# Reordering the first weight slabs and the quarters of the first shift and scale at the start of an eight-core diffusion-step kernel

## The chip, the cores and the metric

One Trainium2 chip, all 8 cores, one launch. Each core computes its own 128 tokens; no core waits for another. The metric is the device time in microseconds of the slowest core; lower is better.

## The reference, cut to what matters

```python
def trunk_layer(x, cond, w_mod, b_mod, norm_pre, norm_post, ffn_w_in, ffn_w_out, ...):
    mod = (jax.nn.silu(cond) @ w_mod + b_mod)[:, None, :]
    sh1, sc1, g1, sh2, sc2, g2, sh3, sc3, g3 = jnp.split(mod, N_MOD, axis=-1)
    h = rms_norm(x, norm_pre[0]) * (1.0 + sc1) + sh1
    x = x + 0.5 * g1 * rms_norm(swiglu(h, ffn_w_in[0], ffn_w_out[0]), norm_post[0])
    ...
```

D_MODEL is 1024, D_FF 2816, 512 tokens stand beside each core's weights in the first feed-forward part, everything is fp32. Only the first three lines matter here: the first shift and scale (`sh1`, `sc1`), `h`, and its product with the first columns of `ffn_w_in`.

## The kernel before, in words

Weights are read as slabs of 512 KB (128 partitions x 1024 fp32). TensorE multiplies in a mode that wants each fp32 number as a high and a low part, so a weight slab becomes two tiles, `W_hi` (a copy by ScalarE, in `advance_to`) and `W_lo` (the rest, by VectorE in `first_low` for the first six slabs, by GpSimd from the seventh on). The activation `h` is likewise `Hhi` (ScalarE, `h1_parts`) and `Hlo` (VectorE, `h1_low`), in 8 tiles k = 0..7 of 128 channels by 512 tokens. A finished product is three matmuls for each k: high by high, high by low, low by high.

**The beginning.** `h` can't be made before `sh1` and `sc1` are known, and these are a product of SiLU(cond) with 16 slabs of `w_mod`. The kernel does this in four **quarters** q = 0..3, each good for the two tiles k = 2q and 2q+1. A quarter is a chain:

- SyncE issues four copies of 512 KB each into `EM` (`early_pieces`, L352 to L362; `EM` has two pairs of buffers, so quarters 2 and 3 wait for the products of quarters 0 and 1, `early_used`).
- TensorE multiplies them in two halves v = 0, 1 of 16 small matmuls (`early_product`, L475 to L486; each half waits for its own two copies).
- ScalarE copies the result out of PSUM (`early_copy`, L889 to L894).
- TensorE turns it into columns with 8 matmuls (`early_sum`, L488 to L493).
- VectorE adds the bias and forms the scale (`early_modulation`, L1181 to L1193), makes `H32` for k = 2q and 2q+1 (L1239), and after ScalarE's `Hhi` makes `Hlo` (L1223).

**The six first slabs** of `ffn_w_in` (called slabs 0 to 5 here, banks 0, 2, 1, 3, 4, 5) are loaded among these quarters, by SyncE, in one queue: quarter 0, slabs 0 to 3, quarter 1, slabs 4 and 5, quarter 2, quarter 3 (L364 to L367). TensorE works on them as tiles of `h` come free: `first_slabs(ns, ks)` (L496 to L509) issues the three matmuls for each slab in ns and each k in ks, and waits for `h1_lo` of that k and, at k = 0, for the slab's `W_lo`. I call the six matmuls of one slab and one pair of tiles a **unit**; there are 6 slabs x 4 pairs = 24 units. The order of units, products and sums is written out by hand (L522 to L549), and so are ScalarE's order (L901 to L914) and VectorE's order of `first_low` and `h1_low` (L1235 to L1248). Each engine works strictly in its order.

`keep_warm(n)` (L513) issues n matmuls of 128x128 on constants whose result nobody reads; they stand where TensorE would otherwise have nothing to do.

From unit 24 on the kernel goes through the rest of `ffn_w_in`, `ffn_w_out`, the mixers and the second feed-forward part. None of that is touched.

Of the kernel before, what the change touches and what calls it, by code (L numbers as in the profile page):

```python
# [4 lines left out]
P = 128  # L5
# [97 lines left out]
def part_slot(n):  # L103

    return n if n < FIRST else n % PARTS
# [7 lines left out]
def mixer_kernel(nc, xT, slabs, z_slabs, vecs, const, tables, state_in, y, state_out):  # L113
    top = [(nc.sbuf_base + 31) // 32 * 32]

    def place(name, shape, dtype, at=None):
        size = mybir.dt.size(dtype)
        for n in shape[1:]:
            size *= n
        if at is None:  # L120
            at = top[0]
            top[0] = (at + size + 31) // 32 * 32
        return nc.alloc_sbuf_tensor_at(name, shape, dtype, offset=at)
# [30 lines left out]
    mean_d = place("mean_d", [P, P], fp32)  # L154
# [125 lines left out]
    B = [nc.alloc_psum_tensor(f"B{n}", [P, WIDE], fp32) for n in range(8)]  # L280
# [3 lines left out]
    def sem(name):  # L284
        if name not in sems:
            sems[name] = nc.alloc_semaphore(name)
        return sems[name]
# [6 lines left out]
    def landed(i):  # L294
        s, before, _ = SLOTS[i]
        return slab_in[s], 16 * (before + 1)
# [4 lines left out]
    def split_done(i):  # L301

        if i in PART:
            n = PART[i] + 1 - LOWS["out0A"]
            return (sem("w_lo_vector"), n) if n > 0 else (w_lo, PART[i] + 1)
        return sem("w2_lo"), PART2[i] + 1
# [38 lines left out]
    @block.sync  # L345
    def _(sp):
        sp.dma_start(VEC[:, :], vecs).then_inc(sem("vec_in"), 16)
        for n in range(4):
            sp.dma_start(X[:, 2 * n:2 * n + 2, :], xT[:, 2 * n:2 * n + 2, :]).then_inc(sem(f"x_in{n}"), 16)


        def early_pieces(q):  # L352

            for v in (0, 1):
                if q >= 2:
                    sp.wait_ge(sem("early_used"), 2 * (q - 2) + v + 1)
                first = 4 * (2 * v + q // 2)
                src = slabs[first:first + 4].rearrange("a p n -> p a n")
                for kk in range(2):
                    at = kk * WIDE + q % 2 * QUARTER  # L360
                    sp.dma_start(EM[2 * (q % 2) + v][:, kk::2, :], src[:, :, at:at + QUARTER])\  # L361
                        .then_inc(sem(f"early_in{2 * q + v}"), 16)  # L362

        for q, first in enumerate(((0, 1, 2, 3), (4, 5), (), ())):  # L364
            early_pieces(q)
            for n in first:
                sp.dma_start(RAWS[n][:, :], slabs[EARLY + n]).then_inc(slab_in[n], 16)  # L367
        common = RING
        for i, (stage, n) in list(enumerate(ORDER))[RING:]:
            s, _, last = SLOTS[i]  # L370

            if last is not None and (last in PART or last in PART2):
                sp.wait_ge(*split_done(last))
            elif last is not None and last in USED:
                sp.wait_ge(slab_used, USED[last])
            elif last is not None:
                sp.wait_ge(mod_used, MODS.index(last) - EARLY + 1)
            if i == MID_TAKEN:

                sp.wait_ge(slab_used, USED[AT["out0A", FT - 1]])  # L380
            if i == AT["z", 0]:

                sp.wait_ge(slab_used, USED[AT["out0B", FT - 1]])
                sp.dma_start(TAB[:, :], tables[:, 0:T_LEVEL]).then_inc(sem("tab_in"), 16)
                sp.dma_start(S0[:, :, :, :], state_in).then_inc(sem("state_in"), 16)
            if i == AT["z", 4]:
                sp.wait_ge(sem("h2_aff"), 4)
                sp.dma_start(LVL[:, :, :], tables[:, T_LEVEL:T_END].rearrange("p (a b) -> p a b", b=P))\
                    .then_inc(sem("level_in"), 16)
            if stage in LOADED_ALONE:  # L390
                src = z_slabs[n]
            else:
                src = slabs[common]
                common += 1
            sp.dma_start(RAWS[s][:, :], src).then_inc(slab_in[s], 16)
        sp.wait_ge(sem("s_out"), 2 * NH)
        sp.dma_start(state_out, SOUT[:, :, :, :]).then_inc(sem("stored"), 16)
        for b in range(2):
            cols = slice(b * WIDE, (b + 1) * WIDE)
            sp.wait_ge(sem("y_final"), b + 1)  # L400
            sp.dma_start(y[:, cols], YO[:, cols]).then_inc(sem("stored"), 16)
        sp.wait_ge(sem("stored"), 48)
# [14 lines left out]
    def _(pe):  # L417
        mm = nc.tensor.matmul

        def ready(i):  # L420

            if i in PART or i in PART2:
                pe.wait_ge(*split_done(i))
            else:
                pe.wait_ge(*landed(i))
# [62 lines left out]
        def early_sum(q):  # L488

            pe.wait_ge(sem("early_copied"), q + 1)  # L490
            for a in range(4):
                m = mm(B[7 - q % 2][:, a:a + 1], ACC[:, q % 2, a * P:(a + 1) * P], ones[:, :], start=True, stop=True)
            m.then_inc(sem("early_sum"), 1)  # L493


        def first_slabs(ns, ks):  # L496

            for n in ns:
                i = AT["in0", n]
                out = B[FIRST_BANKS[n]][:, :]  # L500
                if ks[0] == 0:
                    ready(i)
                for k in ks:
                    pe.wait_ge(sem("h1_lo"), k + 1)
                    wh, wl = parts(i, k)
                    mm(out, wh, Hhi[:, k, :], start=k == 0, stop=False)  # L506
                    mm(out, wh, Hlo[:, k, :], start=False, stop=False)
                    m = mm(out, wl, Hhi[:, k, :], start=False, stop=k == KT - 1)
                if ks[-1] == KT - 1:  # L509
                    m.then_inc(slab_used, 1)  # L510

        pe.wait_ge(sem("ones_set"), 1)
        def keep_warm(count):  # L513

            for n in range(count):
                mm(B[6][:, 0:P], mean_d[:, :], mean_d[:, :], start=True, stop=True)

        keep_warm(WARM)
        for n in range(4):
# [8 lines left out]
        pe.wait_ge(sem("ones_set"), 3)  # L528
        early_sum(0)
        keep_warm(13)  # L530
        first_slabs((0, 1), (0, 1))
        early_product(1)
        first_slabs((2,), (0, 1))
        early_sum(1)
        first_slabs((3,), (0, 1))
        pe.wait_ge(sem("x_std"), 1)
        first_slabs((4, 5), (0, 1))
        first_slabs((0, 1), (2, 3))
        early_product(2)
        first_slabs((2,), (2, 3))  # L540
        early_sum(2)
        first_slabs((3, 4, 5), (2, 3))
        first_slabs((0, 1), (4, 5))
        early_product(3)
        first_slabs((2,), (4, 5))
        early_sum(3)
        first_slabs((3, 4, 5), (4, 5))
        first_slabs(range(FIRST), (6, 7))
        pe.wait_ge(sem("early_mv"), 4)  # L549
        pe.wait_ge(sem("pick_set"), 1)  # L550
# [149 lines left out]
        for h in range(NH):  # L700
# [5 lines left out]
            for d, tiles in ((1, ((0, 1), (1, 2), (2, 3))), (0, ((3, 3),))):  # L706
                for e, (slot, t) in enumerate(tiles):
                    m = mm(B[d][:, h * P:(h + 1) * P], KWT[h % 2][:, slot, :], VT[:, t, h * P:(h + 1) * P],
                           start=e == 0, stop=e == len(tiles) - 1)
# [39 lines left out]
        for h in range(NH):  # L749
# [11 lines left out]
           start=True, stop=True).then_inc(sem("o_stat"), 1)  # L761
# [99 lines left out]
    def _(act):  # L861
# [3 lines left out]
        def advance_to(last):  # L865

            while split[0] < last:
                n = split[0]
                split[0] += 1
                act.wait_ge(*landed(SPLIT[n]))  # L870
                if n >= FIRST:
                    act.wait_ge(slab_used, USED[SPLIT[part_before(n)]])
                A(Whi[part_slot(n)][:, :], raw(SPLIT[n])[:, :], ACT.Copy).then_inc(sem("w_hi"), 1)  # L873
# [15 lines left out]
        def early_copy(q):  # L889

            act.wait_ge(sem("early_used"), 2 * q + 2)
            if q >= 2:
                act.wait_ge(sem("early_sum"), q - 1)
            A(ACC[:, q % 2, :], B[7 - q % 2][:, :], ACT.Copy).then_inc(sem("early_copied"), 1)  # L894

        def h1_parts(k):

            act.wait_ge(sem("h1_t"), k + 1)
            A(Hhi[:, k, :], H32[:, k, :], ACT.Identity, bias=MVf[:, k:k + 1]).then_inc(sem("h1_hi"), 1)
# [2 lines left out]
        advance_to(2)  # L902
        h1_parts(0)
        h1_parts(1)
        advance_to(4)
        early_copy(1)
        advance_to(6)
        h1_parts(2)
        h1_parts(3)
        early_copy(2)  # L910
        h1_parts(4)
        h1_parts(5)
# [217 lines left out]
    def _(dve):  # L1130
# [102 lines left out]
                .then_inc(sem("x_pair"), 1)  # L1233
        dve.wait_ge(sem("x_std"), 1)
        link(V.reciprocal(RR0[:, :, :], RR0[:, :, :]))  # L1235
        for q, lows in enumerate((((0,), (1,), (2, 3, 4)), ((5,), (), ()), ((), (), ()), ((), (), ()))):
            early_modulation(q)
            for k in (2 * q, 2 * q + 1):
                V.scalar_tensor_tensor(H32[:, k, :], X[:, k, :], AV[:, 0, k:k + 1], RR0[:, 0, :], ALU.mult, ALU.mult)\  # L1239
                    .then_inc(sem("h1_t"), 1)  # L1240
            for n in lows[0]:
                first_low(n)
            h1_low(2 * q)
            for n in lows[1]:
                first_low(n)
            h1_low(2 * q + 1)
            for n in lows[2]:
                first_low(n)  # L1248
# [473 lines left out]
```

## Time and profile before

| what | value |
|---|---|
| device time, median of 3 runs | 709.25 us (706.43 to 709.4) |
| profiled execution, its own time | 708.37 us |
| span of its slowest core (core 7), first to last instruction | 706.5 us |
| spans of the 8 cores | 703.2 to 706.5 us |
| PE busy | 685.1 us, 97% of the span |
| DVE, ACT, POOL busy | 64%, 42%, 14% |
| DMA | 154.15 MB, mean 218 GB/s |

PE is TensorE's matmul, DVE VectorE, ACT ScalarE, POOL GpSimd, SP SyncE. The row of the page that cuts the span in 40 slices of 17.7 us shows PE at 7 tenths in the first slice and 9 in nearly all others. All times in the trace are in us from the start of the span of the core that the row belongs to.

### The profile page before, as it was taken

What the parts mean: (1) busy time and instruction counts of PE and PEld (TensorE: products, weight loads), DVE (VectorE), ACT (ScalarE), POOL (GpSimd) and SP (SyncE); (2) the same over time, 40 slices, a digit from 0 to 9 for tenths busy, and PEclk for the clock granted to TensorE, in tenths of its full rate; (3) what the DMA queues carried; (4) which work ended last, traced back from release to release, by engine and by line L of the source; (5) the groups of instructions that cost most, each with busy time, mean ns of one, the idle gap of its engine ahead of it and who ended that gap; (6) DMA issues with size and microseconds to landing.
All of it is one profiled execution on the core that took longest, in us unless ns stands there. A gap on an engine that the chain in (4) does not pass through costs nothing.

```text
span 706.5 us, 9948 instructions; the slowest of 8 cores (703.2 to 706.5 us)
## 1 busy us (share of the span) xinstructions
PE 685.1 (97%) x4070; PEld 596.4 (84%) x4070; DVE 455.2 (64%) x597; ACT 295.8 (42%) x387; POOL 99.1 (14%) x42
## 2 busy tenths in 40 slices
PE   9799999999999999899999999999999998899996
PEld 7477888788878878799999999988888996788884
DVE  2642668676666757434479755748634568998995
ACT  5333332232322322233354435423332347788874
POOL 0001463544635442000000000000000000000000
PEclk9999999999999999899999999999999999999998
DMA  8993676678677877355379548994311049699993
GB/s 242 301 304 114 181 231 240 233 247 258 215 251 223 254 243 223 112 189 180 120 225 355 201 141 268 284 350 160 122 57 60 1 149 311 238 315 340 322 340 130
DMA packets 48525, 154.15 MB, mean 218 GB/s; under 512 B 4704, under 2 KB 13152, under 8 KB 48480
## 3 DMA queue, kind: packets, MB, share of 16 engines
q1 hardware_dynamic: 48336, 153.45, 66.8%
q8 instruction: 32, 0.52, 0.3%
q14 instruction: 13, 0.11, 0.1%
q10 hardware_dynamic: 144, 0.07, 0.0%
HBM read 152.45 MB, written 1.05 MB: 217 GB/s over the span
## 4 chain that ended last, share of the span: by engine, by line
PE 90%; DVE 4%; SPq 3%; DMA 2%; ACT 1%; issue 0%; DVEq 0%; ACTq 0%
PE B L439 11%; PE B L441 11%; PE B L440 11%; PE B L447 7%; PE B L598 6%; PE B L599 6%; PE B L600 6%; PE B L783 5%; PE B L785 4%; PE B L784 4%; PE B L667 2%; PE B L666 2%; PE B L668 2%; SPq L361 2%; DMA EM<-slabs 2%; PE B L506 1%
## 5 line engine op out<-in xcount | busy, mean ns | idle before, releaser
L873 ACT ACTIVATE W_hi<-RAW 128x1024 fp32r<-128x1024 f32 x104 | 110.0, 1058 | 201.5 <-DMA RAW<-slabs 99.9
L439 PE MATMUL B<-Hhi,W_hi 128*128 128x512 f32 (+1 forms) x368 | 140.2, 381 | 0.4 <-issue 0.4
L440 PE MATMUL B<-Hlo,W_hi 128*128 128x512 f32 (+1 forms) x368 | 139.8, 380 | 0.0
L441 PE MATMUL B<-Hhi,W_lo 128*128 128x512 f32 (+1 forms) x368 | 139.8, 380 | 0.0
L410 POOL TENSOR_TENSOR W_lo<-RAW,W_hi 128x1024 fp32r<-128x1024 f32 x38 | 98.9, 2608 | 173.2 <-ACT W_hi L873 173.2
L1175 DVE SCALAR_TENSOR_TENSOR SUMS<-RAW,SILU,SUMS 128x512 f32<-128x512 f32 x98 | 112.4, 1147 | 3.0
L1255 DVE TENSOR_TENSOR W_lo<-RAW,W_hi 128x1024 fp32r<-128x1024 f32 x60 | 73.2, 1224 | 50.1 <-ACT W_hi L873 49.5
L598 PE MATMUL B<-MID,W_hi 128*128 128x256 f32 x352 | 101.7, 289 | 2.1 <-DVE W_lo L1255 2.1
L599 PE MATMUL B<-MID,W_hi 128*128 128x256 f32 x352 | 100.8, 286 | 0.0
L600 PE MATMUL B<-MID,W_lo 128*128 128x256 f32 x352 | 100.8, 286 | 0.0
L1477 DVE TENSOR_TENSOR W_lo<-RAW,W_hi 128x1024 fp32r<-128x1024 f32 x74 | 88.1, 1221 | 7.5 <-ACT W_hi L1063 5.8
L1063 ACT ACTIVATE W_hi<-RAW 128x1024 fp32r<-128x1024 f32 x74 | 77.8, 1061 | 13.4 <-PE B L785 11.3
L439 PEld LDWEIGHTS B<-Hhi,W_hi 128*128 128x128 f32 x368 | 69.2, 188 | 16.1 <-issue 3.1
L441 PEld LDWEIGHTS B<-Hhi,W_lo 128*128 128x128 f32 x368 | 69.2, 188 | 13.2
L440 PEld LDWEIGHTS B<-Hlo,W_hi 128*128 128x128 f32 x368 | 69.2, 188 | 13.0
L598 PEld LDWEIGHTS B<-MID,W_hi 128*128 128x128 f32 x352 | 68.9, 196 | 3.2 <-DVE W_lo L1255 2.2
L599 PEld LDWEIGHTS B<-MID,W_hi 128*128 128x128 f32 x352 | 68.9, 196 | 0.1
L600 PEld LDWEIGHTS B<-MID,W_lo 128*128 128x128 f32 x352 | 68.8, 195 | 0.0
L1270 DVE TENSOR_TENSOR MID<-MID,B 128x512 f32<-128x512 f32 x22 | 15.1, 686 | 69.0 <-PE B L441 62.1
L447 PEld LDWEIGHTS B<-H_A,RAW 128*128 128x128 f32 x384 | 43.3, 192 | 0.1
L447 PE MATMUL B<-H_A,RAW 128*128 128x128 f32 x384 | 43.4, 275 | 0.0
L783 PE MATMUL B<-W_hi,Nhi 128*128 128x512 f32 x88 | 35.5, 403 | 0.6 <-DVE W_lo L1477 0.5
(220 smaller groups left out, 906.8 us busy)
## 6 DMA issues: line engine op xcount, KB each, us to landing
RAW<-slabs SPq DMA_DIRECT2D x258, 512.0 KB, 6.1
EM<-slabs SPq DMA_DIRECT2D x16, 512.0 KB, 11.1
RAW<-z_slabs SPq DMA_DIRECT2D x8, 512.0 KB, 11.6
X<-xT SPq DMA_DIRECT2D x4, 512.0 KB, 9.1
TAB<-tables SPq DMA_DIRECT2D x1, 896.0 KB, 6.8
LVL<-tables SPq DMA_DIRECT2D x1, 896.0 KB, 11.5
S<-state_in SPq DMA_DIRECT2D x1, 512.0 KB, 8.3
state_out<-SOUT SPq DMA_DIRECT2D x1, 512.0 KB, 14.5
```

Source lines behind the costliest of these rows:

```text
L410: nc.gpsimd.tensor_tensor(Wlo[s][:, :], raw(SPLIT[n])[:, :], Whi[s][:, :].bitcast(fp32), ALU.subtract)\
L439: mm(out, wh, hi, start=k == 0, stop=False)
L440: mm(out, wh, lo, start=False, stop=False)
L441: m = mm(out, wl, hi, start=False, stop=k == KT - 1)
L447: m = mm(out, raw(i)[:, (first + k) * P:(first + k + 1) * P], x[k], start=k == 0, stop=k == len(x) - 1)
L598: mm(out, wh, hi, start=k == 0 and n % 2 == 0, stop=False, skip_group_check=True)
L599: mm(out, wh, lo, start=False, stop=False, skip_group_check=True)
L600: m = mm(out, wl, hi, start=False, stop=k == FT - 1, skip_group_check=True)
L873: A(Whi[part_slot(n)][:, :], raw(SPLIT[n])[:, :], ACT.Copy).then_inc(sem("w_hi"), 1)
L1063: A(W2hi[m % PARTS2][:, :], raw(SPLIT2[m])[:, :], ACT.Copy).then_inc(sem("w2_hi"), 1)
L1175: m = V.scalar_tensor_tensor(acc, w, SILU[:, k:k + 1], acc, ALU.mult, ALU.add)
L1477: V.tensor_tensor(W2lo[m % PARTS2][:, :], raw(SPLIT2[m])[:, :], W2hi[m % PARTS2][:, :].bitcast(fp32), ALU.subtract).then_inc(sem("w2_lo"), 1)
```

## The change

The slabs between quarters are moved: three slabs, not four, go ahead of quarter 1's copies; slabs 3 and 4 stand between quarters 1 and 2; slab 5 stands between quarters 2 and 3. TensorE's, ScalarE's and VectorE's orders are changed to go with it. No instruction of the real work is added or removed; on TensorE 20 constant matmuls (4 and 16) are new, and all constant matmuls now write bank 5.

```diff
-        for q, first in enumerate(((0, 1, 2, 3), (4, 5), (), ())):
+        for q, first in enumerate(((0, 1, 2), (3, 4), (5,), ())):
             early_pieces(q)
...
-                mm(B[6][:, 0:P], mean_d[:, :], mean_d[:, :], start=True, stop=True)
+                mm(B[5][:, 0:P], mean_d[:, :], mean_d[:, :], start=True, stop=True)
...
         keep_warm(13)
-        first_slabs((0, 1), (0, 1))
+        first_slabs((0, 1, 2), (0, 1))
         early_product(1)
-        first_slabs((2,), (0, 1))
+        keep_warm(4)
         early_sum(1)
+        pe.wait_ge(sem("x_std"), 1)
+        keep_warm(16)
+        first_slabs((0, 1), (2, 3))
         first_slabs((3,), (0, 1))
-        pe.wait_ge(sem("x_std"), 1)
-        first_slabs((4, 5), (0, 1))
-        first_slabs((0, 1), (2, 3))
         early_product(2)
         first_slabs((2,), (2, 3))
         early_sum(2)
-        first_slabs((3, 4, 5), (2, 3))
+        first_slabs((3,), (2, 3))
+        first_slabs((4,), (0, 1))
+        first_slabs((4,), (2, 3))
         first_slabs((0, 1), (4, 5))
         early_product(3)
         first_slabs((2,), (4, 5))
         early_sum(3)
-        first_slabs((3, 4, 5), (4, 5))
+        first_slabs((3, 4), (4, 5))
+        for ks in ((0, 1), (2, 3), (4, 5)):
+            first_slabs((5,), ks)
         first_slabs(range(FIRST), (6, 7))
...
         h1_parts(0)
         h1_parts(1)
+        advance_to(3)
+        early_copy(1)
         advance_to(4)
-        early_copy(1)
-        advance_to(6)
         h1_parts(2)
         h1_parts(3)
+        advance_to(6)
         early_copy(2)
...
-        for q, lows in enumerate((((0,), (1,), (2, 3, 4)), ((5,), (), ()), ((), (), ()), ((), (), ()))):
+        for q, lows in enumerate((((0,), (1,), (2,)), ((), (), (3, 4, 5)), ((), (), ()), ((), (), ()))):
```

`advance_to(n)` makes `W_hi` of slabs up to n - 1. In the last pair of lines each quarter has three lists of slabs: those whose `W_lo` VectorE makes ahead of `Hlo` of tile 2q, between the two, and after both.

## Rows read from the trace of the kernel before

**Rows 1.** Spans of the cores and mean granted TensorE clock
```profile
core 2: 705.2 us, clock 0.991
...
core 5: 703.9 us, clock 0.996
...
core 7: 706.5 us, clock 0.990
```
**Rows 2.** Timeline, TensorE, core 7 (start us, us, instruction, idle before)
```profile
19.19 1.07 PE L484 MATMUL B<-EM,SC 128*32 128x256 f32 x16 [0.29 <-DMA EM<-slabs]
...
21.95 3.15 PE L516 MATMUL B<-mean_d 128*128 128x128 f32 x26
26.65 0.47 PE L506 MATMUL B<-Hhi,W_hi 128*128 128x512 f32 x1 [1.54 <-DVE Hlo L1223]
...
30.63 1.07 PE L484 MATMUL B<-EM,SC 128*32 128x256 f32 x16
34.20 1.94 PE L484 MATMUL B<-EM,SC 128*32 128x256 f32 x16 [2.49 <-DMA EM<-slabs]
36.06 0.80 PE L506 MATMUL B<-Hhi,W_hi 128*128 128x512 f32 x1
...
46.48 1.93 PE L484 MATMUL B<-EM,SC 128*32 128x256 f32 x32
...
49.84 0.95 PE L492 MATMUL B<-ones,ACC 128*128 128x1 f32 x8
50.65 0.47 PE L506 MATMUL B<-Hhi,W_hi 128*128 128x512 f32 x1
...
57.67 1.93 PE L484 MATMUL B<-EM,SC 128*32 128x256 f32 x32
...
74.21 0.39 PE L439 MATMUL B<-Hhi,W_hi 128*128 128x512 f32 x1
```
**Rows 3.** Timeline, ScalarE, core 7
```profile
22.78 1.06 ACT L873 ACTIVATE W_hi<-RAW 128x1024 fp32r<-128x1024 f32 x1 [1.86 <-DMA RAW<-slabs]
...
27.77 1.06 ACT L873 ACTIVATE W_hi<-RAW 128x1024 fp32r<-128x1024 f32 x1 [0.33 <-DMA RAW<-slabs]
...
48.48 0.60 ACT L894 ACTIVATE ACC<-B 128x512 f32<-128x512 f32 x1 [6.73 <-PE B L484]
```
**Rows 4.** Timeline, VectorE, core 7
```profile
22.20 0.35 DVE L1187 TENSOR_TENSOR MV<-B,VEC 128x2 f32<-128x2 f32 x2 [1.61 <-PE B L492]
...
50.82 0.35 DVE L1187 TENSOR_TENSOR MV<-B,VEC 128x2 f32<-128x2 f32 x2 [7.38 <-PE B L492]
...
52.84 1.42 DVE L1223 SCALAR_TENSOR_TENSOR Hlo<-H,MV,Hhi 128x512 fp32r<-128x512 f32 x2
```
**Rows 5.** Timeline, SyncE, core 7: issue of slab 4, of slab 5
```profile
23.41 4.54 SPq L367 DMA_DIRECT2D RAW<-slabs  x1
...
27.99 0.43 SPq L367 DMA_DIRECT2D RAW<-slabs  x1
```
**Rows 6.** DMA view, core 7: slab 4, then slab 5 (median us to landing)
```profile
RAW<-slabs SPq DMA_DIRECT2D x1, 512.0 KB, 12.0
...
RAW<-slabs SPq DMA_DIRECT2D x1, 512.0 KB, 9.9
```
**Rows 7.** Timeline, SyncE, core 7: issue of quarter 2's last copy
```profile
33.18 1.59 SPq L361 DMA_DIRECT2D EM<-slabs  x1
```
**Rows 8.** DMA view, core 7: that copy (median us to landing)
```profile
EM<-slabs SPq DMA_DIRECT2D x1, 512.0 KB, 12.0
```
**Rows 9.** Timeline, TensorE, core 5: the products of quarters 1 (second half) and 3
```profile
33.79 1.07 PE L484 MATMUL B<-EM,SC 128*32 128x256 f32 x16 [1.78 <-DMA EM<-slabs]
...
56.21 1.93 PE L484 MATMUL B<-EM,SC 128*32 128x256 f32 x32
```
**Rows 10.** Timeline, TensorE, core 2: the same two
```profile
32.75 1.07 PE L484 MATMUL B<-EM,SC 128*32 128x256 f32 x16 [1.90 <-DMA EM<-slabs]
...
57.45 0.85 PE L484 MATMUL B<-EM,SC 128*32 128x256 f32 x12
```

## The prediction

> **What bounds the kernel now.** I read the page's busy times first: TensorE is busy 97% of the span, and the one slice in 40 where it clearly is not is the first. Then the spans of the cores [rows 1]: they lie within 3.3 us, core 7 is the slowest and has the lowest clock shown, core 5 is one of the fast ones with a higher clock. Then TensorE's timeline on core 7 [rows 2]: from the first unit at 26.65 on there is one long stop, 2.49 us ahead of the second half of quarter 1's product at 34.20, and what ended it is the landing of that quarter's last copy. Behind the stop the same 16 small matmuls take 1.94 us instead of the 1.07 of their sister at 30.63: the clock had gone from its upper level (2.4 GHz) towards the lower (1.2 GHz). From there to the last of the 24 units at 74.21 TensorE practically doesn't stop. The same passage on core 5 [rows 9] has a stop of 1.78 us and keeps its clock, on core 2 [rows 10] a stop of 1.90 us and loses it a little later. From the start of that half to quarter 3's product it is 22.42 us on core 5, 23.47 on core 7, 24.70 on core 2. So a lost clock costs 1.05 to 2.3 us here. Behind quarter 3's product the rest is almost constant: span less its start is 647.7 on core 5, 647.75 on core 2, 648.8 on core 7. Hence a microsecond saved or lost in the beginning comes out at the end one to one.
>
> **The copies.** SyncE's queue is one line of 512 KB transfers. Slab 0 lands at 22.78 and slab 3 at 27.77 [rows 3], 1.66 us each. With slab 3 behind quarter 1 instead of ahead, quarter 1's last copy should land at 34.2 - 1.66 = 32.5. Slab 4 landed at 23.41 + 12.0 = 35.4, slab 5 at 27.99 + 9.9 = 37.9 [rows 5, 6], so a slab behind a quarter lands 1.25 us after it and a second one up to 2.5 later; these two are my bounds for a slab. In the new order slab 3 takes slab 4's old place one slab earlier, about 33.8. Quarter 2's last copy landed at 33.18 + 12.0 = 45.2 [rows 7, 8]; it too has one slab fewer ahead: 43.5. Slab 5 comes behind it: 44.8, where it used to be in at 37.9. Quarter 3 has the same bytes ahead as before. SyncE's waits on `early_used` are satisfied earlier than before, and the slab that later reuses slab 5's buffer needs its low half, due near 47, about when SyncE comes to it; it is used 40 us later, so I cost this at nothing; without that cover it would be under a microsecond of SyncE's time.
>
> **TensorE, on core 7.** One unit takes 1.40 us: five units stand between 50.65 and 57.67 [rows 2].
> - Slab 2's unit moves ahead of the product, 30.6 to 31.95. Its low part is made behind tile 1's `Hlo`, over a microsecond ahead. The first half of the product follows to 32.9, the second needs a copy due at 32.5: no stop, no fall of the clock. Product done at 33.95, against 36.1.
> - Now the new cost. No unit may run until tile 2 of `h` is there, as only slabs 0 to 2 have been given their first units. From the end of a product to the bias add it is 22.20 - (19.19 + 1.07) = 1.94 us [rows 2, 4], from the add to the first `Hlo` 52.84 + 0.71 - 50.82 = 2.73 [rows 4]. Units restart at 33.95 + 4.67 = 38.6. In that stretch TensorE does the sum (0.8 us of real work) and 20 constant matmuls of 0.121 us (26 took 3.15 [rows 2]), which hide nothing and cost nothing; about 1.3 us are a bare stop. Before, units of slabs 2 to 5 filled it. This is 3.9 us without real work.
> - ScalarE: slab 3's `W_hi` (1.06 us) now stands between quarter 1's copy of PSUM and `Hhi` of tile 2. It starts near 34.6 and is done at 35.7, ahead of tile 2's need at 37.0. VectorE makes the low parts of slabs 3, 4 and 5 behind `Hlo` of tile 3; slab 3's is ready near 40.6, and TensorE wants it at 38.6 + 2.8 = 41.4. Free, with a margin of 0.8.
> - Three units from 38.6 to 42.8, then product 2; its second half wants the copy of 43.5 at 43.75. Done at 44.75, against 48.4.
> - ScalarE reaches `early_copy(2)` only behind slab 5's `W_hi`: 44.8 + 1.06 + 0.60 (the copy, [rows 3]) = 46.5. TensorE meanwhile has one unit, to 46.15. A stop of 0.35 us. Bounds: 0 (if the slab taken out from ahead saves 2.5 us) and 1.6 (if slab 5 takes the 2.5 us of [rows 5, 6]).
> - The rest: sum to 47.3, five units to 54.3, product 3 to 56.2, one unit, sum to 58.4, eleven units of 1.39 to 73.7. The same arithmetic on the kernel before, from 48.41 on, ends 0.2 us short of 74.21 plus a matmul, so I add 0.2: 73.9, against 74.4.
>
> The sum on core 7 the other way round: from 30.6 to product 2 at 46.48 there are 15.9 us, and the real work in them is two halves of a product (1.86), six units (8.4) and a sum (0.8), so 4.85 us are lost now: the stop of 2.49, the slow clock and some short stops. In their place come 3.9, 0.35 and the 0.2. **Net -0.45 us.** On core 5, which lost no clock, the same working gives +1.0, to 704.9; on core 2, which lost most, -1.2. Core 7 stays the slowest at 706.05. The profiled execution's own time was 708.37, so it would be 707.9; it lies 0.9 under the median of 709.25. Forecast: 709.25 - 0.45 = 708.8 us.
>
> **A rule against the change.** Quarter 0's second half stopped for its copies at 19.19 and slab 0 landed at 22.78 [rows 2, 3]: landings keep roughly to the order of issue. The Trainium skill, "DMA: Bandwidth & Descriptors", section "Two DMAs through the same engine are not ordered", says that nothing orders DMAs across the 16 engines. By that rule the last copy of quarter 1 need not move up by a slab at all, and the sum would be the one of the first rival.
>
> **The rivals.**
> - **The copy doesn't move (0.15).** If the depth of SyncE's queue and not the bytes ahead set its landing, it stays at 34.2. For it: slab 4 was issued at 23.41 and the issue alone took 4.54 us [rows 5], so the queue was full. Against: a full queue drains sooner with fewer bytes in it. Then the product ends at 35.1, everything shifts by 1.15, slab 5 lands at 46.5 and its stop is 0.8: core 7 ends 1.6 later than in my sum, 1.1 over before, 710.3 us. The change then doesn't do what it says.
> - **The lost clock was worth more (0.2).** The median execution's slowest core may have fallen as core 2 did, 1.2 us worse than core 7. If no core falls any more and slab 5 is in time, the gain is 0.45 + 1.2 + 0.35 = 2.0: 707.2 us. For it: two of the three runs are some 3 us over the third. Against: core 5 shows 704.9 at best after the change.
> - **ScalarE stands behind slab 5 (0.12).** The mechanism that turns it slower: `early_copy(2)` waits behind slab 5's `W_hi`. From a landing of 44.5 on core 7 every microsecond is TensorE's. If it lands at 46.0, the second-slab spacing, the stop is 1.6, +1.2 on the sum; and a bare stop of 1.9 us cost core 2 its clock, up to 2.3 more: 709.25 - 0.45 + 1.2 + 2.3 = 712.3 us, slower by 0.43%. Against: slab 5 is alone behind its quarter, as slab 4 was, which took 1.25.
>
> **How the numbers follow.** My case has 0.53. All cases but the tails lie within 0.5% (3.5 us), about what a measurement of this kernel can tell from no change: the beginning's exposed waits are simply not larger. The three runs of before spread over 3.0 us, so the medians alone can move by 1.5. Faster by over 0.5%, under 705.7, needs the second rival and such a drift: 0.07. Slower, over 712.8, needs the third and a drift, or a fall on the slowest core in the new stretch without work: 0.07. Within: 0.86. The range goes from the second rival less a drift to the third: 705.8 to 712.3.
>
> **What the changed profile would show.** Right: the second half of product 1 follows the first without a stop and at 1.07 us; units restart some 4.7 us behind it; quarter 2's PSUM copy on ScalarE stands directly behind slab 5's `W_hi`, and TensorE stops under 1 us ahead of sum 2; the cores' ends of unit 24 come closer together, near 72.7 to 74. Wrong: quarter 1's last copy still at 34; a stop over 1.5 us ahead of sum 2 or of product 2; a granted clock under 1.00 between 34 and 47; or a span less quarter 3's start that is not 648 to 649.

## The result, and the profile after

The changed kernel takes 709.75 us (median of 20 executions), the kernel before beside it 707.97 (20 executions): ratio 1.0026, 95% interval 1.0017 to 1.0035. It is slower by 1.8 us. I had forecast 708.8 and a gain of 0.45; the time lies in the range, the sign is wrong.

In part of the executions the granted clock of whole dies drops to 0.81 for long stretches, so a mean span below is taken over the dies whose four cores all stayed under 712 us, except on the chip of the four `f_` runs, where every execution had such stretches and only differences are used.

The spans of the cores and their clocks, changed kernel:

```profile
core 0: 707.3 us, clock 0.994
...
core 5: 703.1 us, clock 0.999
core 6: 708.1 us, clock 0.990
core 7: 704.6 us, clock 0.996
```

Core 7, the slowest before [rows 1], is now 1.9 us faster in its profile; cores 0 and 6 are the slow ones. Little of the 1.9 us is the change: 0.24 us lies between the first unit and the end of unit 24 (47.56 us before, 47.32 now), 0.4 ahead of the first unit and 1.3 behind unit 24, where nothing was edited. TensorE's timeline on core 7, to be read against [rows 2]:

```profile
26.23 0.47 PE L506 MATMUL B<-Hhi,W_hi 128*128 128x512 f32 x1 [1.20 <-DVE Hlo L1228]
...
27.94 0.50 PE L506 MATMUL B<-Hhi,W_hi 128*128 128x512 f32 x1 [0.78 <-DVE Hlo L1228]
...
31.56 1.93 PE L484 MATMUL B<-EM,SC 128*32 128x256 f32 x32
33.42 1.16 PE L516 MATMUL B<-mean_d 128*128 128x128 f32 x8
34.42 0.95 PE L492 MATMUL B<-ones,ACC 128*128 128x1 f32 x8
35.23 3.82 PE L516 MATMUL B<-mean_d 128*128 128x128 f32 x32
38.80 0.48 PE L506 MATMUL B<-Hhi,W_hi 128*128 128x512 f32 x1
...
43.09 1.93 PE L484 MATMUL B<-EM,SC 128*32 128x256 f32 x32
...
54.29 1.93 PE L484 MATMUL B<-EM,SC 128*32 128x256 f32 x32
```

Both halves of product 1 are now one group of 32 without a stop. The last copy of quarter 1, SyncE's timeline and the DMA view (median us to landing):

```profile
19.73 2.42 SPq L361 DMA_DIRECT2D EM<-slabs  x1
```
```profile
EM<-slabs SPq DMA_DIRECT2D x1, 512.0 KB, 12.0
```

It was issued at 19.73 and landed 12.0 us later, at 31.7 (due at 32.5 by my sum). So the copies did move. But see the two groups of L516: 4 constant matmuls are 8 rows and 16 are 32 rows, for each is two passes of 0.12 us. VectorE's and ScalarE's timelines on core 7:

```profile
37.41 1.41 DVE L1228 SCALAR_TENSOR_TENSOR Hlo<-H,MV,Hhi 128x512 fp32r<-128x512 f32 x2
```
```profile
44.29 1.06 ACT L877 ACTIVATE W_hi<-RAW 128x1024 fp32r<-128x1024 f32 x1 [5.30 <-DMA RAW<-slabs]
45.25 0.58 ACT L898 ACTIVATE ACC<-B 128x512 f32<-128x512 f32 x1
```

Tile 2's `Hlo` was ready at 37.41 + 0.71 = 38.1, the constants held TensorE until 38.8. ScalarE does copy PSUM directly behind slab 5's `W_hi`, as foreseen, in time: in this profile only core 2 had a stop ahead of sum 2 (0.18 us).

Core 6 shows the second thing. TensorE's timeline, then the windows view (PEclk is the number after POOL's) of the same core:

```profile
26.81 0.47 PE L506 MATMUL B<-Hhi,W_hi 128*128 128x512 f32 x1 [0.92 <-DVE Hlo L1228]
...
28.52 0.72 PE L506 MATMUL B<-Hhi,W_hi 128*128 128x512 f32 x1 [0.77 <-DVE Hlo L1228]
29.03 0.63 PE L507 MATMUL B<-Hlo,W_hi 128*128 128x512 f32 x1
...
33.76 1.93 PE L484 MATMUL B<-EM,SC 128*32 128x256 f32 x32
```
```profile
28.00:34.00 6.00, 5.48 (x20) 4.04 (x24) 1.60 (x2) 0.00 (x0) 0.00 (x0) 0.72 0.95 249
```

The clock falls within the first units, 28.5 to 32 us, where the matmul's start to start is 0.43 us instead of 0.23. From the first unit to product 1 core 6 needs 6.95 us, core 7 5.33.

To sum up the opening I measured on all cores of the profiles the time from the first unit to the end of unit 24. Kernels that order the work as before (five profiles, 40 cores): 46.8 us on the mean, between 45.7 and 48.2. Kernels that order it as the changed one (six, 48 cores): 47.32 us, within 0.1, on 33 of the 38 cores that kept their clock, 47.6 to 47.9 on the other five, 48.93 with a fall in the first units (ten cores), 47.7 on the mean.

### The profile page after: what moved, and what is told of

Read it like the earlier page. It is cut to its first block, busy times and chain, and to the rows that moved or that the text cites. A ratio compares the mean times of both kernels' runs of the same rounds, so it can differ in the third digit from the quotient of the medians.

```text
span 708.1 us, 10028 instructions; the slowest of 8 cores (703.1 to 708.1 us)
## 1 busy us (share of the span) xinstructions
PE 688.6 (97%) x4110; PEld 600.8 (85%) x4110; DVE 460.1 (65%) x597; ACT 295.3 (42%) x387; POOL 97.8 (14%) x42
## 4 chain that ended last, share of the span: by engine, by line
PE 91%; DVE 4%; DMA 2%; SPq 1%; ACT 1%; issue 0%; DVEq 0%; ACTq 0%
PE B L439 11%; PE B L441 11%; PE B L440 11%; PE B L447 7%; PE B L602 6%; PE B L603 6%; PE B L604 6%; PE B L787 5%; PE B L789 4%; PE B L788 4%; PE B L670 2%; PE B L671 2%; PE B L672 2%; PE B L506 2%; DMA EM<-slabs 2%; PE B L507 2%
## 5 line engine op out<-in xcount | busy, mean ns | idle before, releaser
L1180 DVE SCALAR_TENSOR_TENSOR SUMS<-RAW,SILU,SUMS 128x512 f32<-128x512 f32 x98 | 106.9, 1091 | 3.0
L1260 DVE TENSOR_TENSOR W_lo<-RAW,W_hi 128x1024 fp32r<-128x1024 f32 x60 | 73.2, 1223 | 50.1 <-ACT W_hi L877 49.4
```

The costliest lines, as they stand in the source:

```text
L1180: m = V.scalar_tensor_tensor(acc, w, SILU[:, k:k + 1], acc, ALU.mult, ALU.add)
```

## Experiments

Two theories. **Overrun**: the surplus constant matmuls delay every core. **Exposed start**: the clock falls in the first units on some cores in both kernels; before, the stop for quarter 1's last copy came behind it and swallowed the delay; now no stop is left to swallow it.

### The kernel before beside itself

No edit.

> The kernel before, unchanged, beside itself: gives the spans and granted clocks of all cores in many executions, to set against those of the changed kernel. Both theories: ratio 1.000 within its interval. Theory 'exposed start' (a fall of TensorE's clock in the first units is hidden by the stop for quarter 1's last copy): the cores' spans vary less than in the changed kernel, few cores above 706.5 us. Theory 'overrun' (only the 16 constant matmuls are to blame): the spans vary as much in both, only shifted.

Ratio 0.9993 (0.9979 to 1.0007). Its profile has no fall in the first units, but five cores lose the clock in the stop for the copy. The mean over the executions of the slowest core's span was 707.0 us, against 707.6 of the changed kernel in its own runs. Not decisive alone.

### Fewer constants behind sum 1

```diff
-        keep_warm(16)
+        keep_warm(13)
```

> The changed kernel with 13 constant matmuls instead of 16 behind sum 1. Each is two passes of 0.12 us, so 3 fewer take 0.72 us, and in the trace of the changed kernel tile 2's Hlo is ready 0.65 to 0.7 us before the last of them ends. Theory 'overrun': every core gains 0.65 us, the time against the kernel before goes from 1.0026 to about 1.0017. Theory 'exposed start' says nothing else for this run, but leaves the slowest cores where a clock fell ahead of product 1. If the clock now falls in the stretch, the gain is lost and more: 1.003 or over.

The profile, core 0, TensorE:

```profile
31.67 1.93 PE L484 MATMUL B<-EM,SC 128*32 128x256 f32 x32
...
35.34 3.15 PE L516 MATMUL B<-mean_d 128*128 128x128 f32 x26
38.33 0.50 PE L506 MATMUL B<-Hhi,W_hi 128*128 128x512 f32 x1
...
42.62 1.93 PE L484 MATMUL B<-EM,SC 128*32 128x256 f32 x32
```

From product 1 to product 2 it is 10.94 to 11.00 us on all eight cores instead of 11.53: the overrun was 0.55 us, and about 0.1 of it is left (core 0's unit starts at 38.33, tile 2's `Hlo` was ready at 38.23). Ratio 1.0004 (0.9994 to 1.0014). One core of eight (core 3) still has the early fall and a span of 707.5, the longest. Core 6 lost its clock earlier still, behind a stop of 2.57 us in quarter 0's product, and began its first unit only at 30.07. The gain doesn't show in every measure: the slowest core's mean is that of the kernel before on this chip (707.4 and 707.3), but the mean of the cores lies 0.9 us over it (705.83 and 704.89), and the changed kernel itself was not run here.

### The old order of copies under the new order of work

```diff
-        for q, first in enumerate(((0, 1, 2), (3, 4), (5,), ())):
+        for q, first in enumerate(((0, 1, 2, 3), (4, 5), (), ())):
```

> The changed kernel with SyncE's order of the kernel before (slab 3 ahead of quarter 1's copies, slabs 4 and 5 behind them); the engines keep the changed orders. Quarter 1's last copy should land 1.5 to 2.4 us later, near 34, and product 1 wait for it: 1.7 us later on a core that kept its clock. Theory 'exposed start': on cores whose clock fell in the first units nothing is lost, as the wait hides the fall; the spans of the cores come together, their median rises by 1.5 us, the slowest by under 0.7 (ratio 1.003 to 1.0045). Theory 'overrun': the whole 1.7 us on every core, ratio 1.005.

Ratio 1.0018 (1.0004 to 1.0032), under my figure. The mean of the cores (706.52) lies 1.6 us over the kernel before's. Product 1 stops 0.43 to 1.23 us on the five cores without an early fall, so their opening takes 48.0 to 48.7 us; of the three with one, two lose nothing in product 1 and one 0.3 us (openings of 48.9 to 50.0). So the stop swallows part of the fall: it costs 1.1 us here (49.4 against 48.3 on the mean), against 1.6 where no stop is left. The new copies are worth about 1 us in this order of work.

### Slab 2's unit in the stretch without work

```diff
-        first_slabs((0, 1, 2), (0, 1))
+        first_slabs((0, 1), (0, 1))
...
-        keep_warm(16)
+        first_slabs((2,), (0, 1))
+        keep_warm(5)
```

> The changed kernel with slab 2's first unit moved behind sum 1, into the stretch without work, ahead of 5 constant matmuls in place of 16. Product 1 now follows slabs 0 and 1 and waits for its last copy (due at 31.7 to 32.6), so it ends about as before or 0.3 us earlier, and the unit of 1.4 us hides in the 2.7 us that the chain needs; no overrun. Both theories: restart 0.65 + 0.3 to 1.0 us earlier. Theory 'exposed start': it also hides up to a microsecond of a clock fall ahead of product 1, so the slowest cores gain 1.5 to 2.5 us, ratio 0.9995 to 1.0005. Theory 'overrun': all cores gain about 1.0 to 1.3, ratio 1.001.

Ratio 0.9993 (0.9981 to 1.0004); the mean of the cores, 705.22, lies 0.3 us over the kernel before's. TensorE's timeline on core 4 shows why not more:

```profile
32.40 1.07 PE L484 MATMUL B<-EM,SC 128*32 128x256 f32 x16 [0.78 <-DMA EM<-slabs]
...
45.96 1.07 PE L484 MATMUL B<-EM,SC 128*32 128x256 f32 x16 [2.35 <-DMA EM<-slabs]
...
48.87 1.05 PE L492 MATMUL B<-ones,ACC 128*128 128x1 f32 x8 [0.24 <-ACT ACC L899]
```

TensorE reaches product 2 earlier and stops for quarter 2's copies, on four of eight cores, 0.24 to 2.35 us. The time that the beginning gains, the queue takes back.

### The changed kernel on the chip of its variants

> The changed kernel, unchanged, on the chip of the other runs, so that spans of all its cores in many executions stand beside those of its variants and of the kernel before. Ratio to the kernel before 1.001 to 1.0035. Theory 'exposed start': mean of all cores' spans within 0.6 us of the kernel before (the working gave gains on some cores, losses on others), the slowest core further off. Theory 'overrun': mean and slowest move by the same amount.

Ratio 1.0023 (0.9995 to 1.005). Mean span 705.2 us (16 dies) against 703.56 (43 dies) of the kernel before, 1.6 us. So mean and slowest moved by about the same, as 'overrun' has it, though its 0.55 us is a third of this; 'exposed start' had not expected it: my working had the mean unchanged. In its first runs the changed kernel has 705.19 too; the kernel before has 704.89 on the chip of the four `c_` runs above and 703.56 here. In its profile there the first unit starts at 26.7 us on the mean and the opening takes 47.3; in the two profiles of its order of work on this chip it is 26.0 and 46.6. Both wait for copies. Whether the changed kernel would also be slower there was not measured.

### Constants in the stops of the opening

```diff
             for v in range(2):
+                if q == 0 and v == 1:
+                    keep_warm(4)
...
-        keep_warm(13)
-        first_slabs((0, 1, 2), (0, 1))
+        keep_warm(16)
+        first_slabs((0,), (0,))
+        keep_warm(3)
+        first_slabs((0,), (1,))
+        first_slabs((1, 2), (0, 1))
```

> The changed kernel with constant matmuls in the three stops ahead of product 1 (4 between the halves of product 0, 3 more ahead of the first unit, 3 between its two tiles). They lie in time that TensorE waits anyway; the first may overrun by up to 0.9 us where quarter 0's last copy is early. Theory 'exposed start': the granted clock stays at 1.00 from 20 to 40 us on all cores, no core needs 5.2 us from the first unit's second tile to product 1 (3.6 on all), the slowest core gains 1.0 to 1.6 us over the changed kernel, ratio 0.9995 to 1.001. Theory 'overrun': nothing changes, ratio as the changed kernel's.

TensorE, core 0 (the lines of the kernel have moved by two):

```profile
26.30 0.47 PE L508 MATMUL B<-Hhi,W_hi 128*128 128x512 f32 x1 [0.25 <-DVE Hlo L1233]
...
27.08 0.83 PE L518 MATMUL B<-mean_d 128*128 128x128 f32 x6
...
31.68 1.94 PE L486 MATMUL B<-EM,SC 128*32 128x256 f32 x32
```

Ratio 0.9999 (0.9985 to 1.0013); all cores 5.3 us from first unit to product 1, none slow; the slowest core's mean 706.0 against 707.6 of the changed kernel and 706.0 of the kernel before. This is the number that 'exposed start' asked for. Mean span 704.67, 0.5 us under the changed kernel's but still 1.1 over the kernel before's, as the overrun is left in.

### Both in one

The two edits together.

> Both repairs: slab 2's unit in the stretch behind sum 1, and constant matmuls in the three stops ahead of product 1. If the two causes add up: 0.7 us over the changed kernel from the overrun and the hidden unit, 1.0 to 1.6 from the clock, ratio 0.998 to 0.9995; if they are one and the same delay seen twice (the copy of quarter 1 sets both), no better than the unit alone at 0.9993.

Ratio 0.9988 (0.9972 to 1.0005), mean span 703.52 against 703.56 of the kernel before: the slowdown is gone, no more.

### The later stop, first try

```diff
             else:
+                keep_warm(8)
                 pe.wait_ge(sem("mod_set"), 1)
```

> The changed kernel with 8 constant matmuls (1.9 us) in the stop of 2.08 us near 293 us, where TensorE waits for the first low part of the second half of ffn_w_out. After this stop the clock fell on 7 of 8 cores of the kernel before and on 5 of 8 of the changed one, for 0.9 to 2.6 us. If that later fall, and not the beginning alone, sets which core is slowest and how far: granted clock 1.00 from 290 to 310 on all cores, spans less quarter 3's start near 649.1 on all (now 649.0 to 651.6), slowest core 1.3 to 2.5 us faster, ratio 0.9985 to 1.0005. If not: ratio as the changed kernel's.

Ratio 1.0044 (1.0024 to 1.0063). I had put them at the wrong place, the start of the second half, where TensorE has no stop; the stop of 2.08 us stayed. It measured something else: 1.9 us of work at 352 us that nothing covers came out as 1.5 us on the mean of all cores, 350 us later.

### Is it the bank?

For the changed kernel, and with 5 in place of 16 for the variant with the unit in the gap:

```diff
-        def keep_warm(count):
+        def keep_warm(count, bank=6):
...
-                mm(B[5][:, 0:P], mean_d[:, :], mean_d[:, :], start=True, stop=True)
+                mm(B[bank][:, 0:P], mean_d[:, :], mean_d[:, :], start=True, stop=True)
...
-        keep_warm(4)
+        keep_warm(4, 5)
...
-        keep_warm(16)
+        keep_warm(16, 5)
```

For the kernel before, `B[6]` becomes `B[5]` in the same line.

> The changed kernel with the constant matmuls of the opening stretch, up to the first unit, back in bank 6; only the 4 and 16 new ones stay in bank 5. Up to the first unit TensorE then has exactly the instructions of the kernel before. In the traces so far the clock fell during the first units (27 to 30 us) on 14 of 48 cores of kernels of the changed kind and on 0 of 16 of the kernel before. Theory 'bank': the fall comes with bank 5; now 0 or 1 of 8 cores fall there, mean of the cores' spans 0.3 to 0.5 us lower, slowest core 1 us faster, ratio 1.001. Theory 'exposed start': the bank does nothing, the fall depends on how the stops lie; 2 or 3 of 8 cores still fall, ratio 1.0015 to 1.003, and the kernel before would show such falls too if more of its traces were read.

> The kernel before with its constant matmuls in bank 5 instead of 6, nothing else. Theory 'bank': 2 or 3 of 8 cores lose the clock at 27 to 30 us; there is a stop of 2.5 us behind it that hides most, so the ratio stays at 1.000 to 1.0007. Theory 'exposed start': as the kernel before, ratio 0.9993 to 1.0007, no more such falls than there.

> The variant with slab 2's unit behind sum 1, and the opening constant matmuls in bank 6. It had 0.9993 (0.9981 to 1.0004) with bank 5, with 3 of 8 cores slow at 29 us. Theory 'bank': no core slow there, ratio 0.9985 to 0.999. Theory 'exposed start': unchanged, 0.999 to 1.0005.

Early falls: 1 of 8, 1 of 8 and 0 of 8 cores. Ratios: 1.013 (1.0003 to 1.0256; so wide that it says little), 0.9994 (0.9972 to 1.0015) and 0.9983 (0.9958 to 1.0008). The fall comes with either bank, so bank 5 isn't needed for it. Counted over all profiles of the study, by order of work: 8 of 40 cores in the old order, 17 of 80 in the new one, 0 of 40 where the stops are filled. By bank it is 24 of 88 with bank 5 and 1 of 32 with bank 6 (stops not filled): that is more than I would put down to chance, although the profiles come from different chips. All 8 early falls of the old order are among its 24 cores with bank 5; the kernel before as it stands, with bank 6, has none on 16 cores, and the new order with bank 6 has 1 on 16. In the spans I see nothing of it: the unit-in-the-gap variant lies 0.3 us over the kernel before with either bank, the kernel before 0.1 us under itself with bank 5. But in both of these a wait for copies is left that can swallow the fall, and the changed kernel with bank 6 has too few executions to tell. Whether the bank, which the change moved from 6 to 5, makes the fall likelier stays open, and with it whether the kernel before itself ever has the fall. That the fall costs nothing in the old order and 1.6 us in the new one doesn't hang on it.

### The later stop, filled

```diff
                 if g == 0 and k == 2:
                     mod_columns()
+                    keep_warm(8)
```

> The changed kernel with 8 constant matmuls (1.9 us) inside the stop of 2.08 us near 295 us, which lies behind the transposing matmuls that follow the third slab of ffn_w_out, and not at the second half's start where an earlier variant had put them and paid 1.7 us for them. Clock 1.00 from 290 to 310 on all cores, span less quarter 3's start 649.0 to 649.3 on each (now up to 651.6), mean of the cores' spans 1.0 us lower than the changed kernel's, ratio 0.9995 to 1.001. If the later fall is not what spreads the cores: ratio 1.002.

```profile
295.30 0.96 PE L471 MATMUL B<-CONST,ROWS 128*128 128x16 f32 x8
296.11 2.03 PE L516 MATMUL B<-mean_d 128*128 128x128 f32 x16
298.33 0.39 PE L602 MATMUL B<-MID,W_hi 128*128 128x256 f32 x1 [0.20 <-DVE W_lo L1261]
```

This is core 0. The same place on core 6 of the changed kernel:

```profile
298.99 0.58 PE L602 MATMUL B<-MID,W_hi 128*128 128x256 f32 x1 [2.07 <-DVE W_lo L1260]
```

The stop of 2.08 us, which stands in every core of both kernels, is 0.20, no clock falls behind it, and the cores with spans under 712 us need 629.7 to 630.0 us from unit 24 to the end. In the kernels without a late filler, on such cores, it is 629.7 to 633.2, in steps of about 1.2: nothing, a short fall, a long one. There is no ratio for this run. Mean span 704.04 (7 dies), 1.2 us under the changed kernel's. The two windows on core 6 of the changed kernel and on core 0 of this one:

```profile
294.00:306.00 12.00, 9.93 (x62) 9.83 (x61) 4.50 (x10) 2.53 (x3) 0.00 (x0) 0.72 0.47 137
```
```profile
294.00:306.00 12.00, 11.80 (x101) 11.61 (x100) 5.86 (x11) 3.17 (x3) 0.00 (x0) 1.00 0.48 158
```

### What was open, on one chip

The second kernel has the edit of the filled opening stops and, behind sum 1, 13 constants:

```diff
         pe.wait_ge(sem("x_std"), 1)
-        keep_warm(16)
+        keep_warm(13)
```

The third is the kernel before, constants in bank 5, with `keep_warm(8)` behind `mod_columns()` as above; the fourth has the unit in the gap, the filled opening stops and that line.

> The changed kernel again, for the same chip as the three below. Ratio 1.002 to 1.003, mean of the cores' spans 1.0 to 1.7 us over the kernel before's; first unit to end of unit 24: 47.3 us on cores without a fall at 27 to 30 us, 48.9 with one, on 1 to 3 of 8.

> Both named costs taken away from the changed kernel and nothing else moved: constant matmuls in the three stops of the opening, and 13 instead of 16 behind sum 1. First unit to end of unit 24: 46.8 us on all eight cores. If the two causes are the whole: mean of the cores' spans within 0.4 us of the kernel before's and the slowest no slower, ratio 0.9985 to 1.0003. If the slowdown also sits elsewhere: mean 0.8 us or more above, ratio over 1.001.

> The kernel before with 8 constant matmuls in the stop of 2.08 us near 295 us (and its constants in bank 5, which did nothing alone). No clock under 1.00 from 290 to 310, rest behind unit 24 at 630.0 us instead of 631.2 to 633.3: mean of the cores' spans 1.3 to 1.8 us lower, ratio 0.9975 to 0.9985. It is the base that the changed beginning has to beat once the later fall is out of the way.

> The changed order of copies with slab 2's unit behind sum 1, constant matmuls in the opening's stops and in the stop near 295 us. If the gains add: 46.3 us from first unit to unit 24 and a rest of 629.8, ratio 0.997 (0.996 to 0.998), that is 0.5 to 1.0 us better than the kernel before with the late stop filled. If the new order of copies brings nothing once the clock is cared for, it is equal to f_before_late.

On this chip the kernel before takes about 748 us. The mean over all cores and executions is precise to 0.25 to 0.45 us (the errors in the table, one standard error).

| kernel | ratio (95%) | mean of all cores, against the kernel before |
|---|---|---|
| changed | 1.0016 (0.9993 to 1.0038) | +1.6 us (error 0.4) |
| changed, stops filled, 13 constants | 1.0007 (0.9988 to 1.0026) | +0.4 (0.35) |
| before, late stop filled | 0.9972 (0.9955 to 0.9989) | -1.1 (0.25) |
| changed, unit in the gap, all stops filled | 0.9983 (0.9962 to 1.0003) | -1.0 (0.3) |

Taking away the two named costs recovers 1.1 of the 1.6 us; its opening was 46.74 to 46.80 us on all eight cores, as expected. The changed kernel's own profile had no early fall here, so 'exposed start' shows in the means only. The kernel before with its late stop filled (and bank 5) shows the swallowing directly. Core 0 (early fall), then core 3 (none), TensorE:

```profile
29.09 0.63 PE L506 MATMUL B<-Hhi,W_hi 128*128 128x512 f32 x1
...
31.79 1.07 PE L484 MATMUL B<-EM,SC 128*32 128x256 f32 x16
33.93 1.07 PE L484 MATMUL B<-EM,SC 128*32 128x256 f32 x16 [1.07 <-DMA EM<-slabs]
```
```profile
29.55 1.07 PE L484 MATMUL B<-EM,SC 128*32 128x256 f32 x16
32.36 1.07 PE L484 MATMUL B<-EM,SC 128*32 128x256 f32 x16 [1.74 <-DMA EM<-slabs]
```

The slow core comes late to the first half and stops less for the second, 1.07 us instead of 1.74. Over the 40 cores of the old order, the 8 with an early fall needed 46.3 us for the opening. Of the others 16 kept their clock throughout the opening and needed 46.25, and 16 lost it around the stop for the copy and needed 47.6. So the early fall costs 0.1 us there, as against 1.6 us in the new order, and the fall around the stop, which the change took away, had cost 1.3.

> The kernel before with the stop near 295 us filled, again. Mean of the cores' spans 1.1 to 1.5 us under the kernel before's, ratio 0.9970 to 0.9985. On an undisturbed chip the slowest core near 704.5 us.

> The changed order of copies with all repairs, again. If the new order is worth something: mean of the cores' spans 0.5 us or more under g_before_late's, ratio 0.996 to 0.9975. If it is worth nothing, as the last pair said (0.16 us worse, within the error): the means within 0.4 us of each other, with the slowest core perhaps a little better, as no core's beginning has a fall.

There is no ratio for the first, and 1.0157 (1.0134 to 1.0181) of the second comes from executions in which a die lies over 712 us, so it says nothing of the kernel. Mean spans: 702.3 us (5 dies) and 702.7 (2 dies, 702.1 and 703.2) against 703.75 (11 dies) of the kernel before. With the late stop filled in both, these runs show no gain of the new order of copies over the old one: -1.0 against -1.1 us on the other chip, 702.7 against 702.3 here. A difference of half a microsecond would be lost in the errors.

## Why the prediction was wrong

- **The copies** moved as forecast, and by more: quarter 1's last copy at 31.7 on core 7 (32.5 said, 34.2 before), no stop in product 1. The first rival (the copy doesn't move) is out: with the old order of copies put back, the stop was back on the five cores without an early fall. The rule of the Trainium skill, "DMA: Bandwidth & Descriptors", section "Two DMAs through the same engine are not ordered", that nothing orders DMAs across the 16 engines, did not show here: fewer bytes ahead meant an earlier landing.
- **The step that failed: "20 constant matmuls of 0.121 us (26 took 3.15 [rows 2]), which hide nothing and cost nothing".** 26 rows of the trace in [rows 2] were 13 in the code, so a constant matmul takes 0.24 us and not 0.121, and the "bare stop" of 1.3 us does not exist. The 16 behind sum 1 held TensorE from 35.23 to 38.80 on core 7, while tile 2's `Hlo` was ready at 38.12; units restarted 5.3 us behind product 1 instead of the 4.67 of the sum. Three fewer gave back 0.55 us on every core.
- **A cover not seen.** I took the stop of 2.49 us as pure loss that the change gives back. It was also the cover for whatever makes TensorE late before it: a clock fall in the first units, seen on a fifth of the cores of either order, though on none of the 16 of the kernel before with its own bank 6. It costs 1.6 us in the changed kernel, and if it hits a fifth of the cores at random, the chance that none of eight has it is 0.8 to the 8th power, 0.17; the slowest core then pays it in most executions (an estimate; the slowest core's mean fell from 707.6 to 706.0 us when the stops were filled). I had asked what a lost clock behind the stop costs, never what is lost ahead of it.
- **The base.** I worked out core 7, a core with a lost clock, to 73.9 against 74.4 before, both counted 0.2 us past the start of the matmul behind unit 24. To that start its opening was to be 73.7 - 26.65 = 47.05 us; cores that keep their clock took 47.32. The near agreement is luck: two misses of opposite sign, the overrun of 0.55, which I left out, and the slab 5 stop of 0.35, which most cores don't have. The miss in sign comes from the kernel before: its mean opening is 46.8, not the 47.6 of core 7, so a core without a fall loses 0.5 us and doesn't gain 0.45. I had +1.0 for core 5 in the same paragraph (by the same working nearer +1.3, from an opening of 45.8) and put my trust in the slowest core staying core 7.
- **"Behind quarter 3's product the rest is almost constant."** The rest behind unit 24 is 629.8, 631.1, 632.3 or more by what the stop near 295 us does to the clock; the 647.7 and 648.8 that I took for constants were two of these levels. The sign of being wrong that I built on them (a span less quarter 3's start that is not 648 to 649) was itself off: in the new order two more units stand behind that start, and it is 649.0 to 651.6.
- **ScalarE behind slab 5**, the rival on the slow side, has its mechanism right and hardly bit in the changed order: the five cores of 48 at 47.6 to 47.9 us lost 0.3 to 0.6 us around sum 2. It bites where TensorE is earlier: in the two profiles with the unit in the gap and all stops filled, one core each stopped 1.0 us ahead of sum 2 and lost its clock behind it. The second rival, a bigger gain from the clock, is out; its ground was real, as the fall around the stop had cost 1.3 us, but on 16 of 40 cores.

What stays open, beside the bank and what it does to the first units: from the opening I can account for 0.9 us of the mean (0.55 overrun, 0.3 early falls), up to 1.2 us on the chip where copies land soonest; the executions there show 1.6. The remaining 0.4 is not placed. The fall near 295 us was no more frequent in the profiles of the changed kernel, so it isn't that one by these samples.

The best version is neither of the two: the kernel before with 8 constant matmuls in the later stop and its constants in bank 5, 0.9972 (0.9955 to 0.9989).

## What to carry to other kernels

Before you remove a stop, ask what lateness it absorbs: delays ahead of a wait for a copy cost nothing as long as the wait is longer than they are, and come out in full once it is gone. With eight cores and the slowest one counting, price what happens to one core in five as if it always happened. Count filler instructions in the code's units and the trace's, and check that the filler ends before what it waits for.

## What the runs showed of the hardware

The clock can fall after quite short stops: on core 6 of the changed kernel it went to the lower level (1.2 GHz, a matmul's start to start 0.43 us for 0.23) at 28.5 us, behind stops of 0.92 and 0.77 us, and came back 3.5 us later; on most cores the same stops did nothing, and two profiles of the same kernel have it on cores 0 and 6 and on cores 0, 3 and 4. A stop of 2.08 us that is the same on every core gave three outcomes (rest of 629.7, about 631.1, about 632.3 us). The Trainium skill, "TensorE: Matmul & The Clock Gate", section "What's actually happening", has the gate follow how busy TensorE has recently been; filling the stops with constants agrees: with the early stops filled 0 of 40 cores fell in the first units, and with the late one filled none of the 16 cores with spans under 712 us fell near 295 us. Two of the 40 fell later in the opening, behind stops of 1.0 us ahead of sum 2 that had no filler (granted clock 0.66 and 0.72 from 45 to 50 us).
